# A two-layer decoder trunk: narrow parameters loaded later, column sums ahead of the turning of x, and modulation units in another place among attention's tasks

## What was changed

Thirteen loads of narrow parameters move from ACT's queue to GpSimd's, behind the second column sum; three of the four gain vectors move there too, with a semaphore of their own. PE sums the scales' columns before it turns x. DVE uses modulation units 6 to 8 between the Newton steps, and scales come after all units of the opening. The plan restarts the turn of the two qk banks after each wide group. In tasks 0 to 7 the places for modulation units found before `turn_probs` are dropped, so that only those after it are left.

```diff
--- before.py
+++ after.py
@@ -200,6 +200,8 @@
     places = {}
     for i, o in enumerate(ops):
         t = o[2]["t"] if o[0] == "scores" else t
+        if o[0] == "turn_probs" and t < 8:
+            places[t] = []
         if t >= 0 and o[0] in ("qk", "v", "gate", "lift", "values") and ops[i + 1][0] != "weigh":
             places.setdefault(t, []).append(i)
     after = {}
@@ -313,6 +315,7 @@
                     self.groups += 1
                     a["group"] = self.groups
                     self.bank = [self.bank[0] + 1, self.bank[1] + 1]
+                    self.qk_turn = 0
                     if kind == "v":
                         self.v_ready[int(a["dst"] >= A_W)] = tuple(self.bank)
                         if a["dst"] + a["width"] == VW:
@@ -580,6 +583,7 @@
         misc_read = sem("misc_read")
         sq_done = sem("sq_done")
         gcol_landed = sem("gcol_landed")
+        gcol_late = sem("gcol_late")
         gate_mm = sem("gate_mm")
         gate_read = sem("gate_read")
         col_sums = sem("col_sums")
@@ -847,6 +851,15 @@
         @block.gpsimd
         def _(pool):
             g = nc.gpsimd
+            loads = [
+                (subg[:, 0, :], subln_g[0].partition_broadcast(P)),
+                (subg[:, 1, :], subln_g[1].partition_broadcast(P)),
+                (bf[:, 0, :], b_forget[0].partition_broadcast(P)),
+                (bf[:, 1, :], b_forget[1].partition_broadcast(P)),
+                (wf[:, 0], w_in[0, :, FC:GC].rearrange("(kb p) n -> p kb n", p=P)),
+            ]
+            loads += [(lamv[:, l, k, :], v[l].partition_broadcast(P))
+                      for l in range(DEPTH) for k, v in enumerate((lam_q1, lam_k1, lam_q2, lam_k2))]
             g.memset(rel[:], 0.0).then_inc(rel_cleared, 1)
             def mod_begin(l, part, n):
 
@@ -872,12 +885,17 @@
             mod_begin(0, 2, 1)
 
             with nc.allow_non_contiguous_dma(reason="gains as columns"):
-                for n, g_ in enumerate((norm_mix_g[0], norm_ffn_g[0], norm_mix_g[1], norm_ffn_g[1])):
-                    pool.dma_start(gcol[:, n, :], g_.rearrange("(kb p) -> p kb", p=P)).then_inc(gcol_landed, 16)
+                pool.dma_start(gcol[:, 0, :], norm_mix_g[0].rearrange("(kb p) -> p kb", p=P)).then_inc(gcol_landed, 16)
 
             pool.wait_ge(col_sums, 2)
+            with nc.allow_non_contiguous_dma(reason="a few small parameters"):
+                for dst, src in loads:
+                    pool.dma_start(dst, src).then_inc(consts_landed, 16)
+
             mod_begin(1, 0, 2)
-            with nc.allow_non_contiguous_dma(reason="two narrow matrices"):
+            with nc.allow_non_contiguous_dma(reason="gains as columns, two narrow matrices"):
+                for n, g_ in ((1, norm_ffn_g[0]), (2, norm_mix_g[1]), (3, norm_ffn_g[1])):
+                    pool.dma_start(gcol[:, n, :], g_.rearrange("(kb p) -> p kb", p=P)).then_inc(gcol_late, 16)
                 pool.dma_start(wf[:, 1], w_in[1, :, FC:GC].rearrange("(kb p) n -> p kb n", p=P))\
                     .then_inc(late_landed, 16)
                 pool.dma_start(wr[:], w_router[0].rearrange("(kb p) n -> p kb n", p=P)).then_inc(late_landed, 16)
@@ -986,15 +1004,6 @@
                 A(u_hi[:, kb, :], ps[:, XT[3][kb % 4], at_:at_ + S], ACT.Identity, scale=mcol[:, 3, 0, kb:kb + 1])                    .then_inc(hx_high, 1)
 
             bias_loads = [(rel[:, 0:N_BIAS], rel_bias), (buck[:], buckets), (block_sb[:], blocked)]
-            loads = [
-                (subg[:, 0, :], subln_g[0].partition_broadcast(P)),
-                (subg[:, 1, :], subln_g[1].partition_broadcast(P)),
-                (bf[:, 0, :], b_forget[0].partition_broadcast(P)),
-                (bf[:, 1, :], b_forget[1].partition_broadcast(P)),
-                (wf[:, 0], w_in[0, :, FC:GC].rearrange("(kb p) n -> p kb n", p=P)),
-            ]
-            loads += [(lamv[:, l, k, :], v[l].partition_broadcast(P))
-                      for l in range(DEPTH) for k, v in enumerate((lam_q1, lam_k1, lam_q2, lam_k2))]
             with nc.allow_non_contiguous_dma(reason="one small vector"):
                 act.dma_start(cond[:], c[0].rearrange("(kb p) -> p kb", p=P)).then_inc(cond_landed, 16)
             act.wait_ge(cond_landed, 16)
@@ -1009,9 +1018,6 @@
             for i in range(NT):
                 for half in range(2):
                     squares(i, half)
-            with nc.allow_non_contiguous_dma(reason="a few small parameters"):
-                for dst, src in loads:
-                    act.dma_start(dst, src).then_inc(consts_landed, 16)
             act.wait_ge(bias_rows, 16)
 
 
@@ -1810,8 +1816,8 @@
             pe.wait_ge(bias_in_landed, 48)
             mm(ps[0:N_BIAS + 1, 7, 0:NJ], rel[:], buck[:], start=True, stop=True).then_inc(bias_prod, 1)
             pe.wait_ge(consts_made, 8)
+            sum_columns(0, 0)
             turn_x(0)
-            sum_columns(0, 0)
             for unit in range(11, 15):
                 pe.wait_ge(mod_used, unit)
                 keep_busy(1, 2)
@@ -1849,13 +1855,13 @@
                 ins.then_inc(dve_step, 1)
                 dve.wait_ge(dve_step, count[0])
 
-            def norm_factors(n):
+            def norm_factors(n, between=()):
 
 
                 y, h, t = [stat[:, c:c + NT] for c in (RS, SQ, TMP)]
                 dve.wait_ge(sq_done, 4 * n + 4)
                 step(STT(h, h, 0.5 * EPS, stat[:, SQ + NT:SQ + 2 * NT], ALU.add, ALU.add))
-                newton(y, h, t)
+                newton(y, h, t, between)
                 if n == 3:
                     return
                 if n:
@@ -1865,17 +1871,22 @@
                 for i in range(NT):
                     TS(diag[:, i, :], ident[:], stat[:, RS + i:RS + i + 1], None, ALU.mult).then_inc(diag_made, 1)
 
-            def newton(y, h, t):
+            def newton(y, h, t, between=()):
 
 
                 step(TS(y.bitcast(I32), h.bitcast(I32), -0.5, float(0x5F3759DF - (1 << 22)) - 2.0 ** 31, ALU.mult, ALU.add))
-                for _ in range(3):
+                for k in range(3):
+                    if k < len(between):
+                        use(between[k])
                     step(TT(t, y, y, ALU.mult))
                     step(TT(t, t, h, ALU.mult))
                     step(STT(y, t, 1.5, y, ALU.subtract, ALU.mult))
 
             def scales(n):
-                dve.wait_ge(gcol_landed, 16 * 2 * DEPTH)
+                if n:
+                    dve.wait_ge(gcol_late, 16 * (2 * DEPTH - 1))
+                else:
+                    dve.wait_ge(gcol_landed, 16)
                 dve.wait_ge(col_sums, 2 * n + 1)
                 STT(mcol[:, n, 0, :], ps[:, SUMS[n][0], 0:KB], 1.0, gcol[:, n, :], ALU.add, ALU.mult).then_inc(col_ready, 1)
 
@@ -2348,12 +2359,10 @@
             TT(vec[:], ps[0:N_BIAS + 1, 7, 0:NJ], block_sb[:], ALU.add).then_inc(misc_read, 1)
             for u in units[3:6]:
                 use(u)
-            norm_factors(0)
-            for u in units[6:12]:
+            norm_factors(0, units[6:9])
+            for u in units[9:]:
                 use(u)
             scales(0)
-            for u in units[12:]:
-                use(u)
             opening = plan.segments["mix0"][0]
             use(opening[0])
             shifts(0)
```

## What the kernel has to compute

```python
for l in range(2):                                   # x: 256 tokens x 1024, fp32
    mod = silu(c) @ w_mod[l] + b_mod[l]              # 6 x 1024: shifts, scales, gates
    sh1, sc1, g1, sh2, sc2, g2 = split(mod, 6)
    h = rms_norm(x, norm_mix_g[l]) * (1 + sc1) + sh1
    # one wide projection of h feeds three attentions:
    #   A differential (lambda from lam_q, lam_k; rms_norm with subln_g),
    #   B dilated windows in 3 groups, C forgetting (gate from b_forget and 6 columns)
    # each is lifted to 1024, merged by sigmoid gates, and projected by w_out
    x = x + g1 * hybrid_mixer(h, w_in[l], b_forget[l], lam_q1[l], ..., rel_bias, w_out[l])
    h = rms_norm(x, norm_ffn_g[l]) * (1 + sc2) + sh2
    f = swiglu(h) if l == 0 else moe_swiglu(h)       # dense; then top 2 of 8 experts
    x = x + g2 * f
return rms_norm(x, final_norm_g)
```

## Baseline

| what | before |
|---|---|
| median of 3 runs | 1919.12 us (1917.49 to 1920.71) |
| the profiled execution's own time | 1916.95 us |
| span in its trace | 1915.2 us |
| PE busy | 1852.3 us (97%) |
| DVE busy | 1537.7 us (80%) |
| ACT busy | 1207.2 us (63%) |
| DMA share and granted TensorE clock, 20 to 40 us | 1.00, 1.00 |
| the same, 40 to 60 us | 0.94, 0.83 |
| first use of a narrow parameter (`wf_hi` on ACT) | 58.81 us |

### Profiler output for the unedited kernel

The page is one execution under the profiler, slowest core; times in us unless marked ns, Lnnn a source line. Parts: engine busy times, 40 slices in busy tenths (PEclk is TensorE's granted clock), DMA queues, the critical chain, the costliest instruction groups (busy, mean ns, idle before and its releaser), DMA issues.

```text
span 1915.2 us, 30597 instructions
## 1 busy us (share of the span) xinstructions
PE 1852.3 (97%) x9956; PEld 1565.6 (82%) x9956; DVE 1537.7 (80%) x1986; ACT 1207.2 (63%) x1589; POOL 44.0 (2%) x58
## 2 busy tenths in 40 slices
PE   4999999999999999999999999999999999999996
PEld 3889887799997798877788888888888888888885
DVE  6688767655456776665899999999999999999997
ACT  2545444454445445444687787878878788787884
POOL 3000000000000000000300000000000000000000
PEclk9999999999999999999999999999999999999998
DMA  9887776566665676757599999999999999999992
GB/s 294 264 243 230 234 238 222 156 192 180 196 187 163 200 221 179 219 181 246 175 395 394 363 384 342 394 371 363 378 348 388 373 359 378 353 388 371 351 380 106
DMA packets 327016, 545.87 MB, mean 285 GB/s; under 512 B 20836, under 2 KB 138026, under 8 KB 326938
## 3 DMA queue, kind: packets, MB, share of 16 engines
q1 hardware_dynamic: 318354, 534.85, 81.3%
q0 software_dynamic: 2528, 7.34, 1.2%
q10 hardware_dynamic: 6056, 2.66, 0.5%
HBM read 542.63 MB, written 2.15 MB: 284 GB/s over the span
## 4 chain that ended last, share of the span: by engine, by line
PE 86%; DVE 8%; ACT 3%; issue 2%; DMA 1%; SPq 0%; DVEq 0%; ACTq 0%
PE ps L1296 26%; PE ps L1298 26%; PE ps L1297 26%; DVE w_lo L1921 2%; PE ps L1538 2%; DVE mod L1931 2%; PE ps L1676 1%; PE ps L1493 1%; ACT w_hi L1031 1%; PE ps L1513 1%; DMA raw<-in_w_mod 1%; ACT prob L1091 1%; DVE merged L2068 1%; PE ps L1500 0%; DVE lifted L2065 0%
## 5 line engine op out<-in xcount | busy, mean ns | idle before, releaser
L2191 DVE TENSOR_TENSOR e_lo<-e_raw,e_hi 128x1024 fp32r<-128x1024 f32 x672 | 788.2, 1222 | 28.4 <-ACT e_hi L1179 9.9
L1179 ACT ACTIVATE e_hi<-e_raw 128x1024 fp32r<-128x1024 f32 x672 | 701.7, 1062 | 141.8 <-PE ps L1298 141.8
L1296 PE MATMUL ps<-e_hi,xg_hi 128*128 128x512 f32 x896 | 353.8, 395 | 1.1 <-issue 0.6
L1298 PE MATMUL ps<-e_hi,xg_lo 128*128 128x512 f32 x896 | 349.4, 390 | 0.0
L1297 PE MATMUL ps<-e_lo,xg_hi 128*128 128x512 f32 x896 | 348.6, 389 | 0.0
L1921 DVE TENSOR_TENSOR w_lo<-raw,w_hi 128x1024 fp32r<-128x1024 f32 x184 | 219.5, 1199 | 101.9 <-ACT w_hi L1031 99.6
L1296 PE MATMUL ps<-ht_hi,w_hi 128*128 128x256 f32 x864 | 249.3, 289 | 7.7 <-ACT vals L1067 4.7
L1298 PE MATMUL ps<-ht_hi,w_lo 128*128 128x256 f32 x864 | 245.0, 284 | 0.0
L1297 PE MATMUL ps<-ht_lo,w_hi 128*128 128x256 f32 x864 | 245.0, 284 | 0.0
L1031 ACT ACTIVATE w_hi<-raw 128x1024 fp32r<-128x1024 f32 x184 | 189.0, 1036 | 77.1 <-PE ps L1298 53.5
L1298 PEld LDWEIGHTS ps<-e_hi,xg_lo 128*128 128x128 f32 x896 | 168.1, 188 | 36.0
(11 more groups left out here) (261 smaller groups left out, 2323.8 us busy)
## 6 DMA issues: line engine op xcount, KB each, us to landing
e_raw<-in_w_exp_gate SPq DMA_DIRECT2D x224, 512.0 KB, 5.5
e_raw<-in_w_exp_up SPq DMA_DIRECT2D x224, 512.0 KB, 6.0
e_raw<-in_w_exp_down SPq DMA_DIRECT2D x224, 512.0 KB, 5.5
raw<-in_w_in SPq DMA_DIRECT2D x136, 512.0 KB, 5.0
raw<-in_w_mod SPq DMA_DIRECT2D x96, 512.0 KB, 5.0
raw<-in_w_ff_gate SPq DMA_DIRECT2D x22, 512.0 KB, 4.6
raw<-in_w_ff_up SPq DMA_DIRECT2D x22, 512.0 KB, 4.2
raw<-in_w_ff_down SPq DMA_DIRECT2D x22, 512.0 KB, 4.4
```

Of the source, the lines that this page charges most:

```text
L1179: A(e_hi[:, hl, :], e_raw[:, slot, :], copy).then_inc(e_high, 1)
L1296: mm(dst, lhs[0], rhs[0], start=start, stop=False)
L1298: return mm(dst, lhs[1], rhs[0], start=False, stop=stop)
L2191: TT(e_lo[:, k % HE, :], e_raw[:, k % RE, :], e_hi[:, k % HE, :].bitcast(F32), ALU.subtract)\
```

## Forecast, written ahead of the run

PE, busy for 97% of the span, was taken as the bound, so gains had to shorten the opening or fill gaps in the mixers: 1919.1 - 2.0 - 2.1 = 1915.0 us, 8 in 10 between 1910.5 and 1919.5.

## On the chip

Run time stayed within half a per cent, up by 0.41%.

The changed kernel takes 1924.01 us (median of 10 runs, 1922.12 to 1928.18), the kernel before 1916.49 us (10 runs, 1915.04 to 1920.71). The ratio is 1.0041, 95% interval 1.0029 to 1.0052: 7.5 us slower, where 4 us of gain had been forecast.

A forecast was written before the change was run, and what follows sets the result against it.

The forecast's parts named there:

- the modulation units move off the stretch between the softmax and the turned probabilities: Mixers, tasks 0 to 7: PE idles 8.4 us in three windows over both layers; a quarter, 2.1 us, would be gained.
- The opening, forecast at 2.0 us: Before PE has weights: moving narrow loads, 2.4 us of DMA time, lands weights sooner; units 6 to 8 refill earlier; gain 2.0 us.
- The turn of the banks: Plan's two qk banks: restarting their turn changes nothing, since the count of qk units is already even.
- The rival that was named: Opening: GpSimd's thirteen late loads miss ACT's need at 56 to 58 us, stall some 5 us, 1920 us; slower by over 0.2%: 0.08.
- The start of the sum: Whole kernel: the time before the change, taken as 1919.1 us, from which both gains were subtracted.

## Looking back

### Why the prediction was wrong

**The main cause.** The change was forecast to save 4 us and cost 7.5 us (1924.0 against 1916.5 us, ratio 1.0041, interval 1.0029 to 1.0052), because its new places for the modulation units put more of DVE's work into stretches of the mixers whose length DVE sets. With the old places put back in the changed kernel and nothing else, the time was 1915.9 us; with the new places alone in the kernel before it was 1927.3 us, against 1916.8 us without them. And it is the number of units per stretch that costs. With the new places kept but the quotas (how many units each task gets) set so that the crowded stretches (between tasks 2 and 3, 4 and 5, 7 and 8) hold as many units as before, the time was 1916.7 us. With the old places kept and quotas that crowd these stretches, it was 1924.0 us. In the changed kernel's trace 9.4 us are lost between the first and the last task of the mixers. About 5.5 us of it is what the new places cost at full clock, longer and shorter stretches taken together, and 4.1 us came with two spells in which the granted clock had fallen to half. That the crowding brings on such spells is likely but not shown: of eight traces, three of the four crowded ones have them in the mixers and none of the four others.

**Step that failed: the modulation units move off the stretch between the softmax and the turned probabilities, for a gain of 2.1 us.** PE's idle time in the three windows of the mixers was read rightly as 8.4 us, but which way the units would move was taken from the plan's words and not from DVE's order. In place of a gain of 2.1 us the new places cost 8.1 us (1924.0 against 1915.9 us). DVE works about two projection units ahead of PE, so a unit planned behind the turned probabilities of one task runs before the reciprocal of the next. As the old places went, two units met between the reciprocals of tasks 2 and 3 where one had been, one more between 4 and 5 (four in layer 0, three in layer 1), five in place of three between 7 and 8 of layer 0, and three in place of two in layer 1. Most cost 1.2 us each, one unit's time on DVE: 13.26 us became 14.46 us in both layers, 10.59 us became 12.98 us. Between 4 and 5 one more cost 1.1 us in layer 0 and 0.4 us in layer 1, and between 7 and 8 of layer 1 0.9 us. The stretches that got fewer returned little, because DVE doesn't set their length: 3 to 4 of layer 0 stayed at 6.66 us with none in place of one, though DVE's busy time in it fell from 5.6 to 4.5 us, and 5 to 6 of layer 0 gave 0.9 us for two. Neither did the place within a stretch matter in task 2 to 3: with the old places restored in tasks 3 and 5 alone the reciprocal of task 3 stood free of a unit just ahead of it, the stretch still took 14.46 us and the kernel 1923.4 us. In one stretch, layer 1's 4 to 5, place did count: two units gave 15.92 us at the old places and 15.15 us at the new, three gave 17.12 and 16.34 us.

The Trainium skill, "TensorE: Matmul & The Clock Gate", section "Architectural detail: the array is 16× 32×32, not 1× 128×128", says that the queues of ACT and DVE are strictly first in, first out. The trace agrees: the reciprocal at 98.78 us stands right behind the unit of 1.28 us that began at 97.58 us.

**The opening, forecast at 2.0 us.** That the narrow loads held up the weights was right. With the late loads, and without the new order of the opening and the new places, the kernel took 1913.6 us, 3.2 us less than before, and ACT's queue, which had taken 20.2% of the DMA engines from 20 to 32 us, took 0.3% in the changed kernel. What the step missed is the other half of the edit. It held that the reordered units could only help, since their buffers refill earlier. The weights did land 4.7 us earlier, but 4.4 us of it came with the late loads and the old order too. By then the path ran elsewhere, through the first column sum that now stands ahead, the turning of x, sixteen filler products and the second column sum. Late loads with the new order took 1915.9 us, so the order gave back 2.3 us. Against the kernel before (1916.8 us in that series) this is a gain of 0.9 us, ratio 0.9994, interval 0.9985 to 1.0004. So less than half of the 2.0 us was found, and it isn't clear of noise. In the changed kernel DVE had ended its last shift unit at 26.18 + 9.61 = 35.8 us, and PE began to sum at 39.0 us, behind fillers put there to keep it busy. No run took the fillers out.

**The turn of the banks.** It was forecast to do nothing, and nothing in the stretches asks for it: with the old places restored, and the turn still changed, every stretch from task 0 to task 8 has its old length within 0.02 us. No run changed the turn alone.

**The rival that was named.** Late parameters stalling the opening, 1920 us, did not happen: in the changed kernel ACT used the first of them at 56.3 us with no wait before it. The time did end on the other side, but for a reason that the prediction didn't name.

**The start of the sum.** It began at 1919.1 us, the median of three runs. With ten runs the kernel before takes 1916.5 us, and against that the forecast of 1915.0 us stands for a gain of only 1.5 us.

### What to carry to other kernels

In a woven schedule, write down the order in which each engine will really run, lookahead included, and count the movable work between the milestones of the critical chain before moving a place: a place list that becomes shorter does not move work later, it crowds it. Work on an engine that is busy 80% on average can cost its full length in the stretches where that engine sets the pace (1.2 us a unit here), and gives little back where another does. Filler products that keep PE busy belong where the wait behind them can't be ready yet; when the work they wait out moves earlier, they can become the critical path, as the 3.2 us here between the last shift unit and the sum suggest.

### What the runs showed of the hardware that was not expected

**The granted clock fell among the new gaps.** In the changed kernel's trace, after more idle time of PE in tasks 2 to 5 of layer 1, the middle one of these windows ran at half the clock (start:end, length, busy us of PE, its weight loads, DVE, ACT and GpSimd, granted clock, DMA share, GB/s):

```profile
640.00:664.90 24.90, 21.16 (x127) 17.71 (x125) 19.11 (x47) 11.52 (x25) 0.00 (x0) 1.00 0.66 186
664.90:671.70 6.80, 5.95 (x28) 5.95 (x29) 3.85 (x9) 1.38 (x3) 0.00 (x0) 0.50 0.93 273
671.70:690.00 18.30, 18.30 (x151) 17.57 (x150) 15.18 (x42) 10.23 (x24) 0.00 (x0) 1.00 0.58 172
```

PE had been busy for 21.2 of 24.9 us before it. The stretch from task 5 to task 6 took 9.16 us in place of 6.66 us: 2.5 us lost without one more instruction (with the same number of units but no such spell it took 6.65 us in the traces of two other runs). The Trainium skill, "TensorE: Matmul & The Clock Gate", section "Part 1: The HAM clock gate (the "warmup" mystery)", says that the gate knows only two states, half rate (1.2 GHz) and full rate (2.4 GHz). The trace agrees: 0.50, with 1.00 on both sides. The scatter goes with the mean granted clock. Runs of the changed kernel with a mean clock of 0.994 took 1922.1 to 1923.3 us, those with 0.991 took 1928.0 to 1928.2 us. Why a given execution gets more such spells is left open.

**The late narrow loads weighed on the DMA engines far more than their bytes.** Before, ACT's queue moved 2604 packets (0.40 MB) in 20.2% of 16 engines over 12 us, 15 ns a packet. In the changed kernel, 40 to 60 us, GpSimd's queue (q0) is charged with:

```profile
q1 hardware_dynamic: 2842, 2.75, 53.6%
q0 software_dynamic: 604, 0.50, 30.2%
q10 hardware_dynamic: 1040, 1.05, 17.5%
```

That is 12% of the bytes in 30% of the engines' time, or 0.302 x 20 us x 16 / 604 = 160 ns a packet, for packets some five times as long as ACT's. The queue itself is not shown to be the reason. In the same stretch of before, GpSimd's queue had fewer packets of much the same length, at 0.019 x 20 us x 16 / 96 = 63 ns each:

```profile
q0 software_dynamic: 96, 0.07, 1.9%
```

Meanwhile the engines moved 216 GB/s in all (293 GB/s before), and the bias table landed 13.1 us after its issue in place of 6.4 us (8.3 to 9.6 us in the traces of the four other kernels with the late loads). It was paid where it hurt little, as the 1913.6 us with the late loads and the old order show.
